# Building the router's shift row behind a block inverse, with its columns fetched by DMA

**Profiler page.** How to read it: one execution, slowest core, us unless ns; L and a number is a source line. 1 busy time by engine, 2 the same in 40 slices (tenths; PEclk the granted TensorE clock), 3 DMA queues, 4 the chain that set the end, 5 groups by cost and what they waited for, 6 DMA issues and landing times.

```text
span 2156.6 us, 24182 instructions
## 1 busy us (share of the span) xinstructions
PE 2085.1 (97%) x9733; PEld 1151.7 (53%) x9740; DVE 978.5 (45%) x1573; ACT 327.6 (15%) x730; POOL 48.3 (2%) x30
## 2 busy tenths in 40 slices
PE   6999999999999999999999899999999999999999
PEld 3858633333333333333223456877884648868874
DVE  1485444333333333333223245744776267626684
ACT  1132110000010000000000112311110113311110
POOL 0002000000000000000000002000000011000000
PEclk9999999999999999999999999999999999999999
DMA  9558199999999999999999835324442634244441
GB/s 371 213 202 344 46 363 409 429 427 427 427 429 426 428 427 428 427 428 427 428 428 427 306 120 194 137 80 156 156 157 98 213 120 165 97 137 148 146 160 55
DMA packets 132916, 593.53 MB, mean 275 GB/s; under 512 B 9246, under 2 KB 65742, under 8 KB 104650
## 3 DMA queue, kind: packets, MB, share of 16 engines
q1 hardware_dynamic: 132810, 592.01, 69.4%
HBM read 590.91 MB, written 3.18 MB: 275 GB/s over the span
## 4 chain that ended last, share of the span: by engine, by line
PE 80%; DMA 12%; DVE 4%; ACT 2%; issue 1%; POOL 0%; SPq 0%; POOLq 0%; DVEq 0%
PE bank L1604 23%; PE bank L673 21%; DMA ring<-in_w_dram 11%; PE bank L683 8%; PE bank L2733 6%; PE bank L2696 3%; PE bank L1745 2%; PE bank L934 2%; PE bank L2711 2%; PE bank L1585 2%; PE bank L3086 1%; PE bank L1621 1%; DMA ring<-in_w_ada_dram 1%; DVE arena L1269 1%; PE bank L2647 1%
## 5 line engine op out<-in xcount | busy, mean ns | idle before, releaser
L1604 PE MATMUL bank<-ring,arena 128*64 128x512 f32 x2304 | 510.4, 594 | 13.9 <-DMA ring<-in_w_dram 12.2
L673 PE MATMUL bank<-wide,ring 128*128 128x256 f32 x2368 | 516.3, 380 | 2.8 <-ACT wide L2970 2.6
L673 PEld LDWEIGHTS bank<-wide,ring 128*128 128x128 f32 x2368 | 450.3, 191 | 67.4 <-issue 6.1
L1604 PEld LDWEIGHTS bank<-ring,arena 128*64 128x64 f32 x2304 | 160.8, 137 | 353.4 <-issue 319.8
L1245 DVE TENSOR_SCALAR arena<-bank 128x512 f32<-128x512 f32 x32 | 22.1, 692 | 378.1 <-PE bank L1604 378.1
L683 PE MATMUL bank<-ring,wide 128*128 128x512 f32 (+2 forms) x384 | 151.2, 554 | 0.0
L2393 DVE SCALAR_TENSOR_TENSOR arena<-bank,arena 128x254 f32<-128x254 f32 (+1 forms) x176 | 76.6, 477 | 84.7 <-ACT arena L2537 83.2
L683 PEld LDWEIGHTS bank<-ring,wide 128*128 128x128 f32 x384 | 72.6, 190 | 75.1 <-issue 71.8
L1249 DVE RECIPROCAL arena<-arena 128x512 f32<-128x512 f32 x32 | 107.3, 3353 | 1.1
L1421 ACT ACTIVATE arena<-arena 128x512 f32<-128x512 f32 x32 | 20.1, 629 | 494.8 <-DVE arena L1245 494.8
L1604 PE MATMUL bank<-wide,arena 128*64 128x512 f32 x392 | 89.0, 595 | 0.7 <-ACT arena L1425 0.7
(11 more groups left out here) (515 smaller groups left out, 1967.6 us busy)
## 6 DMA issues: line engine op xcount, KB each, us to landing
ring<-in_w_dram SPq DMA_DIRECT2D x144, 2048.0 KB, 26.5
wide<-in_w_dram SPq DMA_DIRECT2D x24, 2048.0 KB, 27.3
arena<-in_w_dram SPq DMA_DIRECT2D x22, 2048.0 KB, 29.4
ring<-in_w_up_dram SPq DMA_DIRECT2D x44, 1024.0 KB, 7.4
ring<-in_w_in_dram SPq DMA_DIRECT2D x21, 2048.0 KB, 8.4
ring<-in_w_ada_dram SPq DMA_DIRECT2D x12, 2048.0 KB, 8.9
ring<-in_w_down_dram SPq DMA_DIRECT2D x10, 2048.0 KB, 7.9
ring<-in_w_out_dram SPq DMA_DIRECT2D x6, 2048.0 KB, 8.5
```

The costliest lines, as they stand in the source:

```text
L673: ins = pe.matmul(B.bank(name, j)[:, i * T:(i + 1) * T], w[:, k, (first + i) * P:(first + i + 1) * P], hT[:, k, :], start=(k == 0), stop=( ...
L1604: ins = pe.matmul(bank[g * SLOTS:(g + 1) * SLOTS, :], lhsT, rhs[:, g * CH:(g + 1) * CH], start=start, stop=stop)
```

**Timings so far.**

| what | value |
|---|---|
| time, median of 3 runs | 2166.76 us (2165.75 to 2167.95) |
| time of the profiled execution, and its span | 2158.39 us, 2156.6 us |
| busy share of the span: TensorE (PE), VectorE (DVE), ScalarE (ACT) | 97%, 45%, 15% |
| chain that ended last, by engine | PE 80%, DMA 12%, DVE 4%, ACT 2% |
| mean granted clock of TensorE | 0.993 |
| stretch 176.00 to 222.70 us (the inverse): TensorE busy | 23.11 of 24.00 and 21.93 of 22.70 us |
| same, 222.70 to 229.20 us | 6.09 of 6.50 us |
| DMA share in 200.00 to 222.70, in 222.70 to 229.20, in 250.00 to 300.00 us | 0.59, 0.00, 0.68 |

**Task.**

```python
# c -> six rows of 1024
shift1, scale1, gate1, shift2, scale2, gate2 = jnp.split(silu(c) @ w_ada + b_ada, 6, axis=-1)
...
# delta rule, one chunk (4 heads, 128 x 128 states)
vb = vc * bc[..., None]; kb = kc * bc[..., None]
u = triangular_solve(I + a_low, vb)
w = triangular_solve(I + a_low, kb * exp(gc)[..., None])
k_dec = kc * exp(gc[..., -1:] - gc)[..., None]
v_new = u - w @ state
o = q_dec @ state + intra @ v_new
state = state * g_last + k_dec^T @ v_new
...
# router: 32 experts, top 4
h = rms_norm(x, norm2_w) * (1 + scale2) + shift2
logits = h @ w_router + b_router
```

**Change tried.** In words: the eight columns of the shift (`shc`) are no longer made by TensorE and ScalarE but by one more DMA from the row's copy in DRAM, in pieces of two elements, issued ahead of the row's broadcast. The product `br` gives one row (one stationary column) in place of 128 equal rows, and it stands behind `wT` in place of ahead of `u0`. VectorE adds the bias to that one row, and a product with a row of ones (`brb`), between `qs` and `od`, spreads it; VectorE copies it out behind `od`. The scaled values, keys and decayed keys are made by VectorE ahead of the updates of levels 0, 1 and 2. The banks of `u0` to `qs` move by this; `od` and what follows keep theirs.

```diff
--- before.py
+++ after.py
@@ -103,7 +103,7 @@
     for lv in range(4):
         p.add(f"bx{lv}", 2)
         p.add(f"xl{lv}", 4 if lv < 3 else 2)
-    for name, n in (("shc", 1), ("br", 1), ("u0", 1), ("u1", 1), ("wT", 1), ("st", 1), ("ws", 1), ("qs", 1), ("od", 2),
+    for name, n in (("u0", 1), ("u1", 1), ("wT", 1), ("br", 1), ("st", 1), ("ws", 1), ("qs", 1), ("brb", 1), ("od", 2),
                     ("catA", 2), ("wo", 4), ("catD", 2), ("h2T", 4), ("rt", 1), ("rl", 1), ("rk", 1)):
         p.add(name, n)
     for name, b in (("cnt", 0), ("gT", 1), ("pos", 0), ("ev", 1), ("r3T", 0), ("ovc", 7)):
@@ -510,6 +510,9 @@
             sp.wait_ge(*B.taken(f"ag{g}"))
             sp.dma_start(mod_rows[g - 1], ada_rows[0:P:32, :]).then_inc(S["mod_out"], 16)
             sp.wait_ge(S["mod_out"], 16 * g)
+            if g == 1:
+                sp.dma_start(split(shc, 4), mod_rows[0, 2:4, :].rearrange("i (c p k) -> p (i c) k", c=2, k=2))\
+                  .then_inc(S["mod_in1"], 16)
             sp.dma_start(mod[:, 4 * g * CH:4 * (g + 1) * CH], mod_rows[g - 1].rearrange("i n -> (i n)").partition_broadcast(P))\
               .then_inc(S[f"mod_in{g}"], 16)
 
@@ -817,17 +820,21 @@
 
             for lv in range(4):
                 last = f"xl{lv - 1}" if lv else "xx"
+                if lv == 0:
+                    v.wait_ge(S["gexp"], 1)
+                    v.tensor_tensor(bg, beta, egc, ALU.mult).then_inc(S["vb"], 1)
+                    v.tensor_tensor(Vt, Vt, per_unit(beta), ALU.mult).then_inc(S["vb"], 1)
+                elif lv == 1:
+                    v.wait_ge(S["vb"], 1)
+                    v.tensor_tensor(KBG, Kt, per_unit(bg), ALU.mult).then_inc(S["vb"], 1)
+                elif lv == 2:
+                    v.tensor_tensor(Kdec, Kt[:, 0:4, :], erem[:, 0, :].unsqueeze(2).to_broadcast([P, 4, P]), ALU.mult)\
+                     .then_inc(S["vb"], 1)
                 for n, j in enumerate(XJOBS if lv < 3 else XJOBS[1::2]):
                     update(f"xl{lv}", n, j, ALU.subtract, (last, n if lv < 3 else 2 * n + 1))
-            v.wait_ge(S["gexp"], 1)
-            then(v.tensor_tensor(bg, beta, egc, ALU.mult))
-            v.tensor_tensor(Vt, Vt, per_unit(beta), ALU.mult).then_inc(S["vb"], 1)
-            v.tensor_tensor(KBG, Kt, per_unit(bg), ALU.mult).then_inc(S["vb"], 1)
-            v.tensor_tensor(Kdec, Kt[:, 0:4, :], erem[:, 0, :].unsqueeze(2).to_broadcast([P, 4, P]), ALU.mult)\
-             .then_inc(S["vb"], 1)
 
             v.wait_ge(*B.ready("br"))
-            v.tensor_tensor(brow, B.bank("br")[:, 0:NE], brt, ALU.add).then_inc(B.free("br"), 1)
+            v.tensor_tensor(brow[0:1, :], B.bank("br")[0:1, 0:NE], brt[0:1, :], ALU.add).then_inc(B.free("br"), 1)
             v.wait_ge(*B.taken("u1"))
             v.wait_ge(*B.ready("ws"))
             v.tensor_tensor(tile4(Vnew, 1), tile4(Vnew, 1), b4("ws"), ALU.subtract).then_inc(B.free("ws"), 1)
@@ -839,6 +846,8 @@
             v.tensor_copy(tile4(O, 0), b4("od", 0)).then_inc(B.free("od", 0), 1)
             v.wait_ge(*B.ready("od", 1))
             v.tensor_tensor(tile4(O, 1), tile4(O, 1), b4("od", 1), ALU.add).then_inc(B.free("od", 1), 1)
+            v.wait_ge(*B.ready("brb"))
+            v.tensor_copy(brow, B.bank("brb")[:, 0:NE]).then_inc(B.free("brb"), 1)
             v.wait_ge(*B.taken("od", 0))
             v.wait_ge(*B.taken("od", 1))
 
@@ -894,8 +903,6 @@
                 for j in range(2):
                     act.wait_ge(*B.ready(f"bx{lv}", j))
                     act.activation(tile4(T1, j), b4(f"bx{lv}", j), ACT.Copy).then_inc(B.free(f"bx{lv}", j), 1)
-            act.wait_ge(*B.ready("shc"))
-            act.activation(shc, B.bank("shc")[:, 0:KT], ACT.Copy).then_inc(B.free("shc"), 1)
             for nm, dst in (("u0", tile4(Vnew, 0)), ("u1", tile4(Vnew, 1)), ("wT", WT), ("st", St)):
                 act.wait_ge(*B.ready(nm))
                 act.activation(dst, b4(nm), ACT.Copy).then_inc(B.free(nm), 1)
@@ -988,28 +995,25 @@
             for i in range(2):
                 pe.wait_ge(*B.taken("xl3", i))
 
-            pe.wait_ge(S["mod_in1"], 16)
-            pe.wait_ge(*B.room("shc"))
-            for k in range(KT):
-                ins = pe.matmul(B.bank("shc")[:, k:k + 1], dealt(mod[0:1, 3 * D:4 * D])[k // 2][:, k % 2, :],
-                                c("ones")[0:1, 0:1], start=True, stop=True)
-            ins.then_inc(B.full("shc"), 1)
-            pe.wait_ge(*B.taken("shc"))
-            pe.wait_ge(*B.room("br"))
-            for k in range(KT):
-                ins = pe.matmul(B.bank("br")[:, 0:NE], shc[:, k:k + 1].to_broadcast([P, P]), wrt[:, k, :], start=(k == 0),
-                                stop=(k == KT - 1))
-            ins.then_inc(B.full("br"), 1)
-            pe.wait_ge(S["vb"], 3)
+            pe.wait_ge(S["vb"], 4)
             four("u0", 0, product(XTm, Vt), 0)
             four("u1", 0, product(XTm, Vt), 1)
             four("wT", 0, product(KBG, XTm), 1)
+            pe.wait_ge(S["mod_in1"], 32)
+            pe.wait_ge(*B.room("br"))
+            for k in range(KT):
+                ins = pe.matmul(B.bank("br")[0:1, 0:NE], shc[:, k:k + 1], wrt[:, k, :], start=(k == 0), stop=(k == KT - 1))
+            ins.then_inc(B.full("br"), 1)
             pe.wait_ge(*B.taken("u0"))
             four("st", 0, product0(Kdec, Vnew), 0)
             pe.wait_ge(*B.taken("wT"))
             pe.wait_ge(*B.taken("st"))
             four("ws", 0, product0(WT, St), 0)
             four("qs", 0, lambda out, u: pe.matmul(out, QTn[:, u, :], St[:, u % 4, :], start=True, stop=True), 1)
+            pe.wait_ge(*B.taken("br"))
+            pe.wait_ge(*B.room("brb"))
+            pe.matmul(B.bank("brb")[:, 0:NE], c("ones")[0:1, 0:P], brow[0:1, :], start=True, stop=True)\
+              .then_inc(B.full("brb"), 1)
             four("od", 0, product(DTm, Vnew), 0)
             pe.wait_ge(*B.taken("ws"))
             four("od", 1, product(DTm, Vnew), 1)
@@ -1072,7 +1076,7 @@
 
         def moe_v(v, then):
             shift, scale = mod[:, 3 * D:4 * D], mod[:, 4 * D:5 * D]
-            v.wait_ge(S["mod_in1"], 16)
+            v.wait_ge(S["mod_in1"], 32)
             v.wait_ge(S["mod_in2"], 16)
             then(v.scalar_tensor_tensor(out=scale, in0=scale, scalar=1.0, in1=normw[1][:], op0=ALU.add, op1=ALU.mult))
             for hp, sp_ in zip(held(normw[1][:]), dealt(shift)):
@@ -1103,7 +1107,7 @@
              .then_inc(S["ms"], 1)
             v.wait_ge(S["rs"], 2)
 
-            v.wait_ge(*B.taken("br"))
+            v.wait_ge(*B.taken("brb"))
             v.wait_ge(*B.ready("rl"))
             for tt in range(TT):
                 ins = v.scalar_tensor_tensor(out=lg[:, tt, :], in0=B.bank("rl")[:, tt * NE:(tt + 1) * NE],
```

**Estimate beforehand.** TensorE's order of work was taken to set the end of this stretch: 6.04 us removed plus 1.21 us from faster products less 1.44 us added gave 5.81 us, so 2166.76 - 5.81 = 2161.0 us, range 2158.5 to 2164.3.

**Outcome.** The kernel needs nearly the same time, 0.3% less.

The changed kernel took 2156.86 us (median of 16 runs, 2150.77 to 2161.83); the kernel before, run beside it, took 2164.99 us. The ratio is 0.997 with a 95% interval of 0.9959 to 0.9981, which is 4.1 to 8.9 us faster. One of the 16 runs of the kernel before took 4405.72 us, twice the others; the ratio leaves it out, and what slowed it isn't known.

What follows compares the result with a forecast made beforehand.

Steps and rivals of the forecast that it cites:

- The sum: Chain from the inverse to the projection: 6.04 + 1.21 - 1.44 = 5.81 us gained.
- The router's one row: Added to TensorE's chain: 16 narrow passes, estimated at 1.28 us from eight passes that took 0.64 us.
- its spreading over the partitions: Added to TensorE's chain: two passes that spread the router's row, estimated at 0.16 us.
- The faster `u0`, `u1`, `wT`: Products straight behind the inverse: 2.80 us in place of 4.01 us at the low clock, 1.21 us less.
- VectorE's scaling isn't on the chain: Scaling of values and keys beside the shift and router products: claimed to run off the chain that sets the end.
- VectorE's waits between the inverse's levels: Each leaves 2.23 us idle; the longest moved operation takes 1.22 us, so all three should fit without delaying an update.
- the 6.04 us: Shift products and copy between the inverse and u0, 228.88 - 222.84 us, claimed as all that stands there.
- The prediction's way to a slower kernel: Narrow row amid delta products lets the clock fall through the 14 us projection: about 2171 us; slower by over 0.2% 0.04.
- The gain reached the end: Projection, router and expert weight stream: released by this chain with DMA idle, so the 5.81 us should reach the end whole.
- the last one, 2166.76 - 5.81 = 2161.0 us with its range: Whole kernel's time: the gain taken from 2166.76 us, giving 2161.0 us, range 2158.5 to 2164.3 us.

Runs made afterwards that it cites:

- the second trace of the changed kernel: The changed kernel run once more, unaltered, against the kernel before: 2156.33 us against 2162.05 us, ratio 0.9967.

**Why the prediction was right in its sum and wrong in its time.**

**The main cause.** The kernel is faster because TensorE now goes from the inverse's last update straight to the products `u0`, `u1` and `wT`, at full clock. The chain from the start of the inverse's last level to the start of the output projection (the stretch, below) fell from 21.02 to 15.16 us, by 5.86 us, in both traces of the changed kernel. Before, 6.04 us of narrow shift products and a copy stood there, and the granted clock fell to 0.50 during them. Two parts of the change had to come together for it: the shift's products off the chain, and VectorE's scaling done ahead of the last level.

**The sum was right as a whole, in part by luck.** The prediction took 5.81 us off that chain; the traces show 5.86. Four sizes in it were off and happened to cancel. The router's one row (16 passes) was priced at 1.28 us, from passes with 32 stationary and 256 moving columns where these have 1 and 32, and took 0.56; its spreading over the partitions was priced at 0.16 us and took 0.33; and the products behind these two narrow groups took 0.39 us longer, which the sum didn't have. The faster `u0`, `u1`, `wT` gave back 1.09 us of the 1.21 us claimed.

**That VectorE's scaling isn't on the chain was right for the kernel before, and too short.** Moving VectorE's scaling of values and keys alone brought nothing: ratio 1.0004, the stretch 22.63 us. But putting it back in the changed kernel gave 5.77 of the 5.86 us back (20.93 us): with the shift's products gone, `u0` waits for the scaling. Fetching the columns by DMA alone, with the wide row still ahead of `u0` and the scaling still behind the inverse, took the stretch only to 19.70 us. The prediction had the scaling fit into VectorE's waits between the inverse's levels, and it does (1.02 of 2.23 us of one wait are left), but it counted the 6.04 us as the worth of the narrow products' removal; they are the worth of both parts together.

**The clock.** The prediction took the slow `u0`, `u1` and `wT` (4.01 us before) for the clock's doing, and that held. In the kernel with the scaling put back, the granted clock was 0.82 while TensorE waited and 0.51 over `u0`, `u1` and `wT`, which took 5.46 us; with filler products in that wait it was 1.00, they took 2.79 us and the stretch 18.22 us. So 3.06 of the 5.77 us were the wait and 2.71 us the clock. The Trainium skill's page "TensorE: Matmul & The Clock Gate", in Part 1, says that "the default state is throttled, and activity releases the throttle". These two runs agree, 0.51 without work in the wait and 1.00 with it. The prediction's way to a slower kernel, a clock that falls behind the narrow row, didn't come: the clock stayed at 1.00, whether the row stood behind `wT` or ahead of `u0` (14.99 us).

**The gain reached the end.** In the two profiled executions the projection starts 1.82 us earlier (4.04 us were lost ahead of the change, 5.86 us gained in it), and the time from there to the end was 1916.6 us before and 1915.7 us after, so nothing was given back between these two. In the second trace of the changed kernel it was 1919.2 us; the traces alone can't tell a loss of a few us there, and it is the paired times that show a gain at the end.

**The step that failed was the last one, 2166.76 - 5.81 = 2161.0 us with its range.** It took the median of three runs of the kernel before as its start. Those three were high: over the 16 runs that they belong to, the kernel's median was 2164.99 us, over the other twelve (without the one of 4405.72 us) 2161.84 us, and over two later sets 2161.58 and 2162.05 us, its runs in one set lying between 2155.87 and 2168.51 us. The range of 2158.5 to 2164.3 us was 5.8 us wide, where single runs of the unchanged kernel spread over 12.6 us and its medians over 5.2 us (2161.58 to 2166.76). From 2164.99 us the same sum gives 2159.2 us, from 2162.05 us 2156.2 us; measured beside these were 2156.86 and 2156.33 us. So of the 4.1 us by which the forecast was too high, 1.8 us are the start, and 2.3 us are the difference of the medians in the first set, 8.13 us where the sum has 5.81 (in the second it was 5.72 us). The paired ratios, 0.997 (0.9959 to 0.9981) and 0.9967 (0.9953 to 0.9981), both hold the 5.86 us of the traces, which are 0.27%. Whether the 6.5 to 7 us at their middle hide another microsecond stays open; the time to the last level, most of it far ahead of the change, differs by up to 6.3 us over the eight traces (218.81 to 225.13 us), which is as much as the change is worth.

**What to carry to other kernels.**

Where two pieces of work run side by side ahead of the next product, taking off the longer one gains only down to the other: look up when the second one ends, and move both. A wait on TensorE costs twice when the clock falls in it, once for the wait (here 3.06 us) and once for the products behind it (2.71 us). A saving of 0.3% has to be forecast as a difference; the absolute time needs a range at least as wide as the runs of the unchanged kernel.

**What the runs showed that was not expected.**

- With the columns alone brought by DMA, the granted clock was 1.00 over 16 passes over 32 columns, 0.55 over the wait of 1.1 us behind them, and 0.50, which is 1.2 GHz, over the next 5.5 us. With 0.90 us of wait and then 16 passes with one stationary column in 0.63 us, the clock stayed at 1.00, 2.4 GHz (row ahead of `u0`).
- A narrow product's price went by the width of its stationary operand: 16 passes over 32 columns took 1.94 us with 128 stationary columns (weight loads 1.83 us) and 0.56 to 0.63 us with one (0.49 us), both at full clock.
- The clock between 156 and 170 us differs between kernels that have the same instructions up to there (0.63, 0.76 and 0.88), and between 0.88 and 0.63 the last level starts some 4 us later.
- The mean granted clock of a whole run was 0.991 or less in 23 of 54 runs of the kernel before (2161.6 to 2168.5 us) and in none of 28 of the changed kernel. The one kept trace at 0.990, of the kernel with the scaling alone moved, has a stretch of 22.63 us, as the clock stayed low longer. So the stretch may cost the kernel before more than 21.02 us in some runs; no trace of such a run of it was kept, so this isn't shown.
